# Attention scores on stacked key parts in two rounded products, issued right behind the transposes

**Profile.** How to read it: one execution, slowest core, us unless ns; L and a number is a source line. 1 busy time by engine, 2 the same in 40 slices (tenths; PEclk the granted TensorE clock), 3 DMA queues, 4 the chain that set the end, 5 groups by cost and what they waited for, 6 DMA issues and landing times.

```text
span 1401.0 us, 17989 instructions
## 1 busy us (share of the span) xinstructions
PE 1230.1 (88%) x6136; PEld 1007.5 (72%) x6136; DVE 847.2 (60%) x1064; ACT 709.3 (51%) x816; POOL 351.8 (25%) x374
## 2 busy tenths in 40 slices
PE   4899999997489999759992899999999999999993
PEld 2677777776368888648881788887777777777772
DVE  4233334433634544345556688888888888888871
ACT  4233444434543333222222677777777777777761
POOL 0221111110122424111122133333323333323320
PEclk9899999999689999769995899999999999999997
DMA  6211111001732211135633699999999999999971
GB/s 227 75 38 38 38 39 38 1 8 33 282 100 68 91 53 48 36 116 210 220 142 137 213 366 370 373 366 358 364 365 355 349 359 363 358 366 358 357 261 37
DMA packets 60945, 279.32 MB, mean 199 GB/s; under 512 B 15184, under 2 KB 16992, under 8 KB 36320
## 3 DMA queue, kind: packets, MB, share of 16 engines
q1 hardware_dynamic: 51168, 261.85, 50.0%
q0 software_dynamic: 9728, 16.82, 4.8%
HBM read 265.75 MB, written 29.65 MB: 211 GB/s over the span
## 4 chain that ended last, share of the span: by engine, by line
DMA 24%; PE 18%; DVE 7%; issue 4%; ACT 2%; POOL 0%; SPq 0%; DVEq 0%; POOLq 0%; ACTq 0%
DMA weights_raw<-w_gate_dram 22%; PE pair L98 5%; PE pair L99 5%; PE pair L100 5%; DVE expert_l L1613 4%; DVE e_xtl L1829 2%; ACT e_xth L1728 2%; PE pair L1352 1%; PE bank L1387 1%; DMA e_xg<-hn_dram,e_ix 1%; PE pair L1774 1%; ACT expert_h L1609 0%; DMA e_ident<-ident_dram 0%; POOL row_dram L1285 0%; PE bank L1781 0%
## 5 line engine op out<-in xcount | busy, mean ns | idle before, releaser
L1613 DVE TENSOR_TENSOR expert_l<-weights_raw,expert_h 128x2048 fp32r<-128x2048 f32 x192 | 428.9, 2284 | 24.3 <-ACT expert_h L1609 24.1
L1609 ACT ACTIVATE expert_h<-weights_raw 128x2048 fp32r<-128x2048 f32 x192 | 365.8, 1914 | 126.6 <-DMA weights_raw<-w_gate_dram 76.8
L98 PE MATMUL pair<-expert_h,e_xth 128*128 128x512 f32 x512 | 206.9, 404 | 24.7 <-DVE e_xtl L1829 24.7
L99 PE MATMUL pair<-expert_l,e_xth 128*128 128x512 f32 x512 | 202.1, 395 | 0.0
L100 PE MATMUL pair<-expert_h,e_xtl 128*128 128x512 f32 x512 | 201.5, 394 | 0.0
L98 PEld LDWEIGHTS pair<-expert_h,e_xth 128*128 128x128 f32 x512 | 97.4, 190 | 53.8 <-issue 29.0
L1704 POOL DMA_INDIRECT out_dram<-e_y,e_ix_y x32 | 96.6, 3019 | 144.6 <-ACT e_y L1738 144.6
L100 PEld LDWEIGHTS pair<-expert_h,e_xtl 128*128 128x128 f32 x512 | 97.0, 189 | 22.1
L99 PEld LDWEIGHTS pair<-expert_l,e_xth 128*128 128x128 f32 x512 | 97.1, 190 | 18.5
L98 PE MATMUL pair<-expert_h,e_hth 128*128 128x512 f32 x256 | 103.2, 403 | 7.7 <-DVE e_htl L1833 7.7
L98 PE MATMUL bank<-a_wh,a_xth 128*128 128x512 f32 x192 | 85.1, 443 | 20.9 <-DVE a_wl L183 19.2
(11 more groups left out here) (269 smaller groups left out, 2272.3 us busy)
## 6 DMA issues: line engine op xcount, KB each, us to landing
weights_raw<-w_gate_dram SPq DMA_DIRECT2D x64, 1024.0 KB, 12.6
weights_raw<-w_up_dram SPq DMA_DIRECT2D x64, 1024.0 KB, 12.9
weights_raw<-w_down_dram SPq DMA_DIRECT2D x64, 1024.0 KB, 13.0
a_raw<-w_in_dram SPq DMA_DIRECT2D x8, 768.0 KB, 6.4
weights_raw<-w_in_dram SPq DMA_DIRECT2D x8, 640.0 KB, 5.3
a_xt<-x_turned_dram SPq DMA_DIRECT2D x8, 512.0 KB, 3.9
a_x<-x_dram SPq DMA_DIRECT2D x8, 512.0 KB, 4.7
b_xt<-x_turned_dram SPq DMA_DIRECT2D x8, 512.0 KB, 3.6
```

What stands on the lines that cost most here:

```text
L98: pe.matmul(out, ah, bh, start=first, stop=False, skip_group_check=True)
L99: pe.matmul(out, ah, bl, start=False, stop=False, skip_group_check=True)
L1609: act.activation(self.part(self.h, j), self.part(self.raw, j), ACT.Copy).then_inc(self.hi[j], 1)
L1613: eng.tensor_tensor(self.part(self.l, j), self.part(self.raw, j), self.part(self.h, j).bitcast(F32), ALU.subtract).then_inc(self.lo[j], 1)
```

**Starting point.**

| | before |
|---|---|
| median of three runs | 1402.51 us |
| the profiled execution, its own time | 1402.76 us |
| its span in the trace | 1401.0 us |
| TensorE matmul busy | 1230.1 us (88%) |
| TensorE weight load busy | 1007.5 us (72%) |
| VectorE busy | 847.2 us (60%) |
| ScalarE busy | 709.3 us (51%) |
| GpSimd busy | 351.8 us (25%) |
| first and last score matmul of phase A | 50.8 us, 336.1 us |

**Computes.**

```python
xn = rms_norm(x, mix_norm_g)
proj = xn @ w_in
qa, ka, va, qb, kb, vb, gb, qc = jnp.split(proj, splits, axis=-1)
qah = rms_norm(split_heads(qa, A_HEADS), qn_a)
kah = rms_norm(split_heads(ka, A_HEADS), kn_a)
out_a = merge_heads(chunked_relpos_attention(qah, kah, split_heads(va, A_HEADS), rel_bias))
...
# chunked_relpos_attention, for each head
scores = jnp.einsum('bhcqd,bhckd->bhcqk', qc, kb).astype(jnp.float32) * (dh ** -0.5)
scores = scores + bias[None, :, None]
scores = jnp.where(valid[None, None, :, None, :], scores, NEG_INF)
probs = jax.nn.softmax(scores, axis=-1).astype(v.dtype)
out = jnp.einsum('bhcqk,bhckd->bhcqd', probs, vb)
```

**Modification.**

- The transposed queries of a head are kept as a rounded part qH and the rest qL, on 128 rows: both halves of the rows hold the same 64 numbers. For the keys, kS holds the rounded part on rows 0 to 63 and the rest on rows 64 to 127. The scores are two fp32r matmuls, qH with kS and qL with kS.
- The transposes of queries and of keys are each 8 of 128x128 for a tile, in two fills of 4 (QT0, QT1, KT0, KT1), where they were one fill of 4. ScalarE takes the rounded part of each fill and VectorE the rest. VectorE writes each normalised head twice, side by side.
- scores(n + 2) stands right behind turn(n), ahead of the fill and of values(n - 1).
- Q, K and V are each filled whole in one slot (Q and V were in two halves); the order of fills is Q, K, QT0, V, KT0, QT1, KT1, with none in the last slot.
- VectorE takes the maxima, and ScalarE the exponentials, two heads ahead of the slot, where it was one head ahead.
- The raw weights of the projection have 8 slots where there were 4; they lie where the low parts are written.

```diff
--- before.py
+++ after.py
@@ -157,9 +157,14 @@
 
     def __init__(self, c, st, name, src, gain, width, slots, raw=None):
         self.src, self.gain, self.slots = src, gain, slots
-        self.raw = sbuf(c.nc, st, f"{name}_raw", [P, slots, width]) if raw is None else raw
         self.h = sbuf(c.nc, st, f"{name}_wh", [P, KD, width], F32R)
+        place = c.nc.sbuf_base
         self.l = sbuf(c.nc, st, f"{name}_wl", [P, KD, width], F32R)
+        if raw is None:
+
+            assert slots == KD
+            raw = c.nc.alloc_sbuf_tensor_at(f"{name}_raw", [P, KD, width], F32, offset=place)
+        self.raw = raw
         self.loaded = [c.sem(f"{name}_w_loaded{i}") for i in range(slots)]
         self.hi, self.lo = c.sem(f"{name}_w_hi"), c.sem(f"{name}_w_lo")
         self.g, self.gained = sbuf(c.nc, st, f"{name}_w_g", [P, KD]), c.sem(f"{name}_w_gained")
@@ -192,15 +197,15 @@
 
     nc = c.nc
     with ExitStack() as st:
-        W = Weights(c, st, "a", rows(d["w_in"], KD)[:, :, 0:3 * AW], d["mix_norm_g"], 3 * AW, 4)
-        NP = AH // 2
+        W = Weights(c, st, "a", rows(d["w_in"], KD)[:, :, 0:3 * AW], d["mix_norm_g"], 3 * AW, KD)
+        HH = AH // 2
         t_ = lambda name, shape, dt=F32: sbuf(nc, st, "a_" + name, shape, dt)
-        kT, V = t_("kt", [P, NP, KEEP * P]), t_("v", [P, KEEP, AW])
+        kS, V = t_("ks", [P, AH, KEEP * P], F32R), t_("v", [P, KEEP, AW])
         bias, ext, rev = t_("bias", [P, AH, 2 * P]), t_("ext", [AH, EXT]), t_("rev", [AH, REL])
         xb, xT = t_("x", [P, D]), t_("xt", [P, KD * P])
         xTh, xTl = t_("xth", [P, KD * P], F32R), t_("xtl", [P, KD * P], F32R)
-        qT = t_("qt", [P, 2, NP, P])
-        qk, qkn, sq = t_("qk", [P, 2, AW]), t_("qkn", [P, 2, AW]), t_("sq", [P, AW])
+        qH, qL = t_("qh", [P, AH, P], F32R), t_("ql", [P, AH, P], F32R)
+        qk, qkn, sq = t_("qk", [P, 2, AW]), t_("qkn", [P, 2, AH, 2, HD]), t_("sq", [P, AW])
         junk = t_("junk", [P, D], BF16)
         Pr, PTs = t_("p", [P, 2, WIN * P]), t_("pt", [P, 2, WIN * P])
         ident = t_("ident", [P, P])
@@ -215,8 +220,9 @@
         O, PJ = c.bank[0], c.bank[1]
 
 
-        Q, K, V_, QT, KT = range(5)
-        pj = Filled(c, "a_pj", 5, [KT], [Q, K, V_, QT])
+        Q, K, QT0, V_, KT0, QT1, KT1 = range(7)
+        QTS, KTS = (QT0, QT1), (KT0, KT1)
+        pj = Filled(c, "a_pj", 7, [QT0, KT0, QT1, KT1])
         s_ = lambda name: c.sem("a_" + name)
         const_in, rev_in, ext_out, bias_in = map(s_, ("const_in", "rev_in", "ext_out", "bias_in"))
         x_in, xt_in, xt_hi, xt_lo = map(s_, ("x_in", "xt_in", "xt_hi", "xt_lo"))
@@ -236,15 +242,16 @@
 
 
 
-        PIECES = [(Q, 0), (Q, 1), K, (V_, 0), (V_, 1), QT, KT]
+        PIECES = [Q, K, QT0, V_, KT0, QT1, KT1, None]
 
         def pieces(t, h):
 
-            return [(t + 1, PIECES[h])] if t + 1 < NT and h < len(PIECES) else []
-
-        def whole(t, h):
-
-            return [(tile, f[0] if isinstance(f, tuple) else f) for tile, f in pieces(t, h) if f not in ((Q, 0), (V_, 0))]
+            return [(t + 1, PIECES[h])] if t + 1 < NT and PIECES[h] is not None else []
+
+        def group(f):
+
+            j = f in (QT1, KT1)
+            return slice(HH * j, HH * j + HH)
 
         @block.sync
         def _(sp):
@@ -302,7 +309,7 @@
 
             def head_scale(t, i):
                 n = 2 * t + i + 1
-                pj.wait_hi(pool, t, Q + i)
+                pj.wait_hi(pool, t, (Q, K)[i])
                 if n >= 2:
                     pool.wait_ge(ssh_done, n - 1)
                 pool.tensor_tensor(sq[:], qk[:, i, :], qk[:, i, :], ALU.mult).then_inc(sq_done, 1)
@@ -338,11 +345,14 @@
                 pj.wait_full(act, t, f)
                 if f in (Q, K):
                     act.wait_ge(rx_done, t + 1)
-                    i = act.activation(qk[:, f - Q, :], PJ[:], ACT.Copy, scale=rx[:, t:t + 1])
+                    i = act.activation(qk[:, f, :], PJ[:], ACT.Copy, scale=rx[:, t:t + 1])
                 elif f == V_:
                     i = act.activation(V[:, t % KEEP, :], PJ[:], ACT.Copy, scale=rx[:, t:t + 1])
+                elif f in QTS:
+                    i = act.activation(qH[:, group(f), :], tiles(PJ[:]), ACT.Copy, scale=gq8[:])
                 else:
-                    i = act.activation(qT[:, t % 2], tiles(PJ[:]), ACT.Copy, scale=gq8[:])
+                    at = (t % KEEP) * P
+                    i = act.activation(kS[:, group(f), at:at + P], tiles(PJ[:]), ACT.Copy, scale=gk[:])
                 i.then_inc(pj.hi, 1)
 
             def exps(n):
@@ -367,46 +377,51 @@
                 if k == 2:
                     sum_squares(0)
             act.wait_ge(gq8_set, 1)
-            for f in range(Q, KT):
+            for f in range(7):
                 take(0, f)
             split_x(1)
             sum_squares(1)
             exps(0)
+            exps(1)
             for t in range(NT):
                 for h in range(AH):
                     n = t * AH + h
                     turned(n)
-                    if n + 1 < N:
-                        exps(n + 1)
-                    for tile, f in whole(t, h):
+                    short = [p for p in pieces(t, h) if p[1] in QTS + KTS]
+                    for tile, f in short:
                         take(tile, f)
-                    if h == AH - 2 and t + 2 < NT:
+                    if n + 2 < N:
+                        exps(n + 2)
+                    if h == 1 and t + 2 < NT:
+                        sum_squares(t + 2)
+                    if not short:
+                        for tile, f in pieces(t, h):
+                            take(tile, f)
+                    if h == AH - 1 and t + 2 < NT:
                         split_x(t + 2)
-                    if h == AH - 1 and t + 2 < NT:
-                        sum_squares(t + 2)
 
         @block.tensor
         def _(pe):
             def fill(t, f):
 
-                f, part = f if isinstance(f, tuple) else (f, None)
-                if part != 1:
-                    pj.wait_before(pe, t, f, t == 0)
+                pj.wait_before(pe, t, f, t == 0)
                 if f in (Q, K, V_):
                     if f == Q:
                         pe.wait_ge(xt_lo, t + 1)
-                    cols = slice((f - Q) * AW, (f - Q + 1) * AW)
-                    for k in range(KD) if part is None else range(4 * part, 4 * part + 4):
+                    j = (Q, K, V_).index(f)
+                    cols = slice(j * AW, (j + 1) * AW)
+                    for k in range(KD):
                         if t == 0 and f == Q:
                             pe.wait_ge(W.lo, k + 1)
                         mm = product(pe, PJ[:], (xTh[:, k * P:(k + 1) * P], xTl[:, k * P:(k + 1) * P]), (W.h[:, k, cols], W.l[:, k, cols]),
                                      k == 0, k == KD - 1)
                 else:
-                    pe.wait_ge(qkn_done, 2 * t + f - QT + 1)
-                    for p in range(NP):
-                        mm = pe.transpose(PJ[:, p * P:(p + 1) * P], qkn[:, f - QT, p * P:(p + 1) * P], ident[:])
-                if part != 0:
-                    mm.then_inc(pj.full, 1)
+                    i = int(f in KTS)
+                    pe.wait_ge(qkn_done, 2 * t + i + 1)
+                    for p, h in enumerate(range(AH)[group(f)]):
+                        twice = qkn[:, i, h].rearrange("p s e -> p (s e)")
+                        mm = pe.transpose(PJ[:, p * P:(p + 1) * P], twice, ident[:])
+                mm.then_inc(pj.full, 1)
 
             def runs(t):
 
@@ -421,15 +436,17 @@
 
             def scores(n):
                 t, h = divmod(n, AH)
-                p, r = h // 2, slice(64 * (h % 2), 64 * (h % 2) + 64)
                 if h == 0:
 
-                    pj.wait_free(pe, t, KT)
+                    pj.wait_free(pe, t, KT0)
+                elif h == HH:
+                    pj.wait_free(pe, t, KT1)
                 if n >= 2:
                     pe.wait_ge(exp_done, n - 1)
                 for slot, at, length in runs(t):
-                    mm = pe.matmul(S[n % 2][:, at * P:(at + length) * P], qT[r, t % 2, p, :],
-                                   kT[r, p, slot * P:(slot + length) * P], start=True, stop=True)
+                    out, keys = S[n % 2][:, at * P:(at + length) * P], kS[:, h, slot * P:(slot + length) * P]
+                    pe.matmul(out, qH[:, h, :], keys, start=True, stop=False, skip_group_check=True)
+                    mm = pe.matmul(out, qL[:, h, :], keys, start=False, stop=True, skip_group_check=True)
                 mm.then_inc(s_done, 1)
 
             def turn(n):
@@ -452,7 +469,7 @@
                 mm.then_inc(pv_done, 1)
 
             pe.wait_ge(const_in, CONSTS)
-            for f in range(5):
+            for f in range(7):
                 fill(0, f)
             scores(0)
             scores(1)
@@ -460,12 +477,12 @@
                 for h in range(AH):
                     n = t * AH + h
                     turn(n)
+                    if n + 2 < N:
```

(41 more changed lines are left out.)

**Outcome.** The kernel now needs 0.86% more time.

| | before | after |
|---|---|---|
| median | 1402.32 us | 1416.87 us |
| ratio to before, 95% interval | | 1.0086 (1.0069 to 1.0102) |
| span of the profiled execution | 1401.0 us | 1414.8 us |
| first transpose of probabilities in phase A | 53.6 us | 63.3 us |
| last normalised output of phase A | 341.9 us | 354.8 us |

The change made the kernel slower by 0.9% by the ratio of the table (14.6 us, or 1.0%, between the medians). Both medians are of nine executions; one of those of the kernel after took 1473.42 us at a mean granted clock of 0.805, is left out of the ratio, and moves the median by 0.15 us only. The last two lines of the table are starts read from the two timelines. Of the 13.8 us of the spans, 9.7 us are there before the loop over heads begins, 3.2 us come in the loop (291.5 us where it was 288.3), and 0.9 us behind phase A.

A forecast was written before the change was run, and what follows sets the result against it. TensorE was taken as the limit in the middle of phase A, with the phases behind it unchanged. The terms -26 -5 +7 +3 gave -21 us, about 1381 us, range 1369 to 1394 us.

The forecast's parts named there:

- What is saved or added on TensorE there is saved or added in the span, as long as the other engines keep up within a slot.: Middle of phase A: TensorE, busy 39.42 of 40 us, is the limit; VectorE has 15.57 and ScalarE 15.21 us.
- The scores fall from 69 us to about 43, 26 us saved.: TensorE's scores, all 64 heads: fp32r rounds at 0.7 to 0.9 us a head replace fp32, saving 26 us.
- 5 us of waits go.: TensorE's waits for ScalarE at the probabilities' transposes, 0.58 us about once a tile, vanish as scores are issued earlier.
- 64 more transposes, 7 us.: Added TensorE work: 64 transposes, four taking 0.43 us, so 7 us.
- 3 us lost at the start and in the short slots.: Tighter ScalarE work in shorter slots and two more start fills with double handovers, partly offset by weight loading: 3 us.
- The way to a slower kernel that the prediction named: 160 narrow rounds, 40 PJ handovers, each half a microsecond more: some 30 us back, 1412 us; slower by over 0.5%: 0.05.

**Why the prediction was wrong.**

The main cause of the slowdown is the place of one operation that the prediction did not speak of. The diff moves the split of the next tile's x into a rounded part (1.04 us of ScalarE) and the rest (1.23 us of VectorE) from slot 7 of 8 to the end of the last slot, shortly ahead of the next tile's Q products, which need it. TensorE then waits 2.6 to 3.1 us at six tile boundaries, 16.7 us in all, and its products start 0.43 us apart in place of 0.23 us for a few microseconds behind them (half the clock), about 10 us more. With the split put back alone, the changed kernel took 1393.11 us in place of 1416.87, and the kernel before with the split moved late alone took 1412.75 us in place of 1402.95. With VectorE's order ahead of the loop mended too, the split's place was worth 19.9 us (1407.61 to 1387.74).

- **"What is saved or added on TensorE there is saved or added in the span, as long as the other engines keep up within a slot."** The condition was the step that failed. It was judged by the mean load of ScalarE and VectorE (some 15 to 16 us of 40), and these engines did have the time: with the split one slot earlier TensorE was busy 39.45 of 40 us. But the split's two steps were started too late: ScalarE began 0.1 us after TensorE was ready for the Q products, which then waited 2.56 us. A mean does not show that. TensorE's busy time did fall, by 10.5 us on the whole page, while the kernel became 14.6 us slower.
- **The scores fall from 69 us to about 43, 26 us saved.** The size for a head was right: 0.71 us for five tiles of keys, where 0.7 to 0.9 was expected and 1.28 us was the cost before. Narrow rounded products of 128 columns start 0.11 us apart, so they did not cost as much as wide ones.
- **5 us of waits go.** The wait for the probabilities at the tile boundary did go: TensorE's waits for ScalarE's exponential were 7.6 us before, 2.0 us of them ahead of the first slot of the loop, and 3.9 us after, all of it ahead of that slot. So 5.6 us in the loop became nothing. But the larger wait for the rest of x took its place at the same boundaries.
- **64 more transposes, 7 us.** Four still take 0.46 us (242.38 to 242.84 in the middle tile). This term was right.
- **3 us lost at the start and in the short slots.** This term was mis-sized. The start alone lost 9.7 us up to the first transpose of the loop in the two traces (of one execution each; with the same instructions ahead of the loop, two executions reached it 5.0 us apart). One wait there was 5.1 us: VectorE's program had the normalising of the keys ahead of the take that frees the bank. With only that order changed the wait was 1.6 us, and the kernel took 1407.61 us, 9.3 us less. The last two fills ahead of the loop each waited 1.6 us for takes by ScalarE and then VectorE, and the first transpose of the loop waited 3.9 us and not 2.0. That loading all raw weights at once gives some of it back is not shown: the take of the first projection starts at 30.1 us, and at 31.8 us in the trace of before, but at 28.9 us in the kernel before with only the split late, which has room for four of the eight parts just as before. In the short slots of the loop the waits for takes were 8.4 us in all (3.5, 1.9, 1.4, 1.3 and 0.3 us in the list of TensorE's waits), where they were 1.4 us before.
- **The way to a slower kernel that the prediction named** (narrow products as dear as wide ones, and 40 handovers of half a microsecond) is not what happened. The loop has 28 such fills and not 40, and the waits for their takes were 8.4 us in all, mostly in the first tiles, where a slot is short; the narrow products were cheap. Its sum, 1412 us, came near the measured time by another way.

With both orders mended, the kernel took 1387.74 us, against 1381 us forecast. So 15.2 of the 21 us were there, and the late split (20 to 24 us) and VectorE's order ahead of the loop (5 to 9 us) took all of it and more. What is not settled is the size of the second: the wait fell by 3.6 us and the loop began 4.3 us earlier, while the medians differ by 9.3 us in one pair and by 5.4 us in the other.

**What to carry to other kernels.**

When a diff moves work in the order of an engine that is not the limit, follow each moved operation to its consumer on the limiting engine and count the time between them; the mean load of the engine does not show it. Shortening the slots of the limiting engine also shortens the time in which helpers can prepare the next tile (the late split cost 8.7 us of waits with the longer slots and 16.7 us with the shorter ones), so their work should be moved earlier in the same change, not later. When a shared bank is freed in two steps by two engines, the second engine's program order ahead of that take is on the path of the next fill.

**What the runs showed of the hardware.**

- A wait of 2.56 us on TensorE between dense stretches was followed by some nine products that start 0.43 us apart, and then by products 0.23 us apart. The granted clock of those 5 us is 0.66: the level of 1.2 GHz at first, then 2.4 GHz. The six waits of 16.7 us thus brought about 10 us more. The length of one wait does not settle it: in the kernel before with only the split late, the products started 0.23 us apart behind a wait of 1.12 us in a middle tile, and 0.43 us apart behind waits of 1.85 and 1.50 us in the first tiles. In the kernel before, the products from 83.23 on in a first tile start 0.43 us apart, and the waits shortly ahead of them were of 0.67 and 1.00 us only. The Trainium skill, TensorE: Matmul & The Clock Gate, section "Wait — 56ns, not 53.3ns?", gives 426.7 ns from start to start for 512 columns at the lower level and N ÷ 2.4 GHz + about 2.5 ns, 215.7 ns, at the upper. The trace agrees on the first (0.43 us); the rounded products here start 0.23 us apart at the upper level, somewhat more than the page's figure.
- Two rounded (fp32r) products of 128 rows replace an fp32 product of 64 rows in 0.71 us for 1.28 us over 640 columns. Those of 128 columns start 0.11 us apart, though their weight load of 128x128 is recorded with 0.19 us; in the trace the next load starts before the one before it has ended.
- The same program of the loop ran at a mean granted clock of 0.96 in 268.6 us in one kernel and of 1.00 in 263.8 us in another, which differ only in VectorE's order ahead of it. Ahead of the loop, two executions of the same instructions ended 5.0 us apart. The time of a profiled execution lay up to 4.4 us from the median of its kernel (1408.35 for 1412.75 us).
